# The down projection of a streaming encoder step: an early load of the first four weight slabs, another order of quarters, and sums made five steps ahead

## The chip, the cores and the metric

The kernel runs on one core of one Trainium2 chip. Its time is device microseconds of one execution; of several runs the median is given. Traces are of one profiled execution.

## The reference, cut to what matters

One encoder layer is computed for 1024 prompt tokens and 64 sample tokens: a mixer (convolution, chunked attention, short convolution), cross-attention into 256 memory tokens, and a dense MLP with squared ReLU. The change touches only the last product of the MLP:

```python
def sq_relu_mlp(xn, w_up, w_down):
    return jnp.square(jax.nn.relu(xn @ w_up)) @ w_down
# per stream, y of shape (tokens, 1024), w_up (1024, 4096), w_down (4096, 1024):
yp = yp + sq_relu_mlp(rmsnorm(yp, norm_ff[l]), w_up[l], w_down[l])
ys = ys + sq_relu_mlp(rmsnorm(ys, norm_ff[l]), w_up[l], w_down[l])
```

## The kernel before, in words

Both streams are held as one matrix of 1092 columns (1088 tokens and 4 of padding), in eight slabs `y(0)` to `y(7)` of 128 rows in the tile `Y`. Every product in float32 is made as three products of split halves: a high half (ScalarE copies into fp32r) and a low half (VectorE subtracts the high half), high by high, high by low, low by high.

The up and the down projection are each made by a seven-product scheme for a 2 x 2 block product (Strassen-like, with shared sums). In the up projection a pair p of weight slabs gives seven products (`product(q)`, q = 7 p + i, `N_PROD` = 105 of them, 24 matmuls each, line 2654); odd pairs are loaded into the raw buffer `RAWX`, even ones into `RAW`. The hidden quarters that come out are finished by VectorE (`combine`, `relu`), squared by ScalarE (`hid_square`), and written by GpSimd's queue to DRAM, with four sums and differences that GpSimd makes of them (`quads`, lines 914 to 941).

The down projection has 7 products of 16 steps, `N_STEP` = 112 steps, each again 24 matmuls (`down(n)`, line 2675). Step n = 16 ii + k needs a left operand (a 128 x 512 slab of a quarter of the weights, or a sum of quarters) and a right operand (a hidden quarter or a sum, reloaded from DRAM by SP, `right_load`, line 765). For each step ScalarE makes the high halves (`down_hi`, lines 1365 and 1367), after step n - 4 has freed the buffers, and VectorE the low halves (`down_lo`, lines 2039 and 2042). The left operands of products 0 and 1 come so:

- product 0 uses quarter A11, 16 slabs in four groups `ZA11[0]` to `ZA11[3]` of 1 MB, loaded by SP (`a11_load`, line 768) one after another once the last products of the up projection have freed their places;
- product 1 uses A21 + A22 - A11, made by VectorE in two operations per step (`down_sum`, lines 2025 and 2027). A21 is loaded in four groups of 1 MB on GpSimd's queue (line 958), each after the one before has landed. A22 is streamed on the same queue, two slabs (512 KB) at a time into two places (`stream_load`, line 660): pairs 0 and 1 ahead of A21, and from pair 2 on (steps 20 and 21 use pair 2) behind A21, each when the sums of the pair two before it have been made.

The sums for step n + 1 stand ahead of the low halves of step n in VectorE's order, and the reading out of the first finished quadrant (`down_evac(0)`, line 2058) stands after the low halves of step 17; step 16 may start on each bank pair once it has been read. GpSimd also reloads `y(0)`, `y(2)`, `y(4)`, `y(6)` (line 950), which the readout adds to, ahead of the first stream pairs; `y(0)` and `y(1)` lie where `RAWX` was. Each engine works through its instructions in order, with waits on semaphores written by hand.

Of the kernel before, what the change touches and what calls it, by code (L numbers as in the profile page):

```python
# [7 lines left out]
F32 = mybir.dt.float32  # L8
# [5 lines left out]
P = 128  # L14
# [28 lines left out]
N_PAIR = 15  # L43
N_PROD = 7 * N_PAIR
KD = 16
N_STEP = 7 * KD

IN_ORDER = [0, 2, 1, 3, 18, 20, 16, 19, 21, 17] + list(range(4, 16))

# [2 lines left out]
class Semaphores:  # L52

    def __init__(self, sem):
# [141 lines left out]
        self.t_out0 = sem("t_out0")  # L196
        self.t_out12 = sem("t_out12")
        self.a11_in = sem("a11_in")
        self.a21_in = sem("a21_in")
        self.ws_in0 = sem("ws_in0")  # L200
        self.ws_in1 = sem("ws_in1")
# [19 lines left out]
def build(nc, xT, memT, slabs, wdn, params, rbrev, ctxa, ctxc, kcT, vc, mkcT, mvc,  # L221
          o_y, o_ca, o_cc, o_k, o_v, o_kc, o_vc, o_mk, o_mv):
    ctx = ExitStack()
    with ctx:
        base = (nc.sbuf_base + 31) // 32 * 32
        TB = 4 * T
        A0, B0, Y0, W0 = base, base + 16 * TB, base + 32 * TB, base + 40 * TB
        R0 = W0 + 3 * 8192

        def at(name, shape, dt, off):  # L230
            return nc.alloc_sbuf_tensor_at(name, shape, dt, offset=off, align_bytes=16)

        def sem(name):
            return ctx.enter_context(nc.semaphore(name))
# [87 lines left out]
        TX = {i: at(f"x1{i}_scaled", [P, 4, HT], F32, B0 + 2 * i * TB) for i in (1, 3)}  # L322
        WQ = [at("wq_hi", [P, 4, 512], F32R, W0 + 8192), at("wq_lo", [P, 4, 512], F32R, W0 + 16384)]
        RAWX = at("w_raw_x", [P, 2, D], F32, Y0)
        SW = at("w_sum", [P, 4, 512], F32, Y0 + 8192)
        TMP = at("prod_tmp", [P, 3, HT], F32, Y0 + 16384)
        HST = at("hid_stage", [P, 2, SEQ + DEC], F32, Y0 + 22912)
# [13 lines left out]
        y2_d = nc.dram_tensor("y2_d", [KT, P, T], F32, kind="Internal").ap()  # L341

        def y(i):
            return Y[:, i * T:(i + 1) * T]
# [4 lines left out]
        s = Semaphores(sem)  # L349
# [249 lines left out]
        def pair_raw(p):  # L599

            return RAW if p % 2 == 0 else RAWX

        def pair_wait(e, p, half):

            if p % 2 == 0:
                e.wait_ge(w_in[half], 448 + 16 * (p // 2 + 1))
            else:
                e.wait_ge(w_inx[half], 16 * (p // 2 + 1))

        def left(p, i):  # L610

            raw = pair_raw(p)
            plain = {0: raw[:, 0, 0:512], 3: raw[:, 0, 512:1024], 6: raw[:, 1, 512:1024]}
            return plain[i] if i in plain else SW[:, {1: 0, 2: 1, 4: 2, 5: 3}[i]]

# [18 lines left out]
        W_A11, W_A12, W_A21, W_A22 = 0, 1, 2, 3  # L634
# [7 lines left out]
        def zone(Z, k):  # L642
            return Z[k // 4][:, k % 4, 0:512]

        def stream_at(ii, k):

            half = k // 2 % 2
            return RAW[:, half, (k % 2) * 512:(k % 2) * 512 + 512]

        def stream_wait(e, ii, k):  # L650

            m = STREAM[ii][0] + k // 2
            e.wait_ge(ws_in[m % 2], 16 * (m // 2 + 1))
# [9 lines left out]
        def down_left(n):  # L663

            ii, k = divmod(n, KD)
            if ii in (0, 4):
                return zone(ZA11, k)
            if ii == 1:
                return zone(ZS, k)
            return zone(ZA21, k) if ii == 2 else stream_at(ii, k)  # L670

        def down_right(x, n):
            return RR[x][n % 8 // 4][:, n % 4]

        def down_slot(n):
            return (N_PROD + n) % 4
# [16 lines left out]
        def _(sp):  # L693
# [64 lines left out]
            def right_load(n):  # L758

                ii, k = divmod(n, KD)  # L760
                if ii == 0:
                    sp.wait_ge(s.b11_out, 16 * (k + 1))
                if n >= 8:
                    sp.wait_ge(s.d_step, n - 7)
                sp.dma_start(down_right(2, n), rd[RIGHT[ii], k]).then_inc(s.r_in[n % 8], 16)

            def a11_load(z):
                sp.dma_start(ZA11[z][:, :, 0:512], wdn[W_A11 * KD + 4 * z:W_A11 * KD + 4 * z + 4]
                             .rearrange("k p c -> p k c")).then_inc(s.a11_in, 16)

            for n in range(4):
                right_load(n)
            sp.wait_ge(s.prod, N_PROD - 5)
            for n in range(4, 8):
                right_load(n)
            sp.wait_ge(s.prod, N_PROD - 4)
            a11_load(0)
            sp.wait_ge(s.a11_in, 16)
            a11_load(1)
            sp.wait_ge(s.prod, N_PROD - 2)  # L780
            sp.wait_ge(s.a11_in, 32)
            a11_load(2)
            sp.wait_ge(s.a11_in, 48)
            a11_load(3)
            for n in range(8, N_STEP):
                if n == KD:
                    sp.wait_ge(s.t_out0, 32 * KD)
# [10 lines left out]
        def _(g):  # L798
# [147 lines left out]
            for q, v in ((s.b11_out, 16 * KD), (s.b21_out, 16 * KD), (s.b22_out, 16 * KD), (s.t_out0, 32 * KD),  # L946
                         (s.t_out12, 32 * KD)):
                g.wait_ge(q, v)
            for m in (0, 2, 4, 6):
                g.dma_start(y(m), y2_d[m]).then_inc(s.y2_back, 16)  # L950
            g.wait_ge(s.sp_lo, N_PROD)
            stream_load(g, 0)
# [2 lines left out]
            for z in range(4):  # L955
                if z:
                    g.wait_ge(s.a21_in, 16 * z)
                g.dma_start(ZA21[z][:, :, 0:512], wdn[W_A21 * KD + 4 * z:W_A21 * KD + 4 * z + 4]
                            .rearrange("k p c -> p k c")).then_inc(s.a21_in, 16)
            for k in range(KD):  # L960
# [12 lines left out]
            for m in range(10, 32):  # L973
                ii, kp = {8: 3, 16: 5, 24: 6}[(m - 2) // 8 * 8], (m - 2) % 8
# [13 lines left out]
        def _(e):  # L988
# [355 lines left out]
            def hid_square(q):  # L1344

                p, i = divmod(q, 7)
                if i < 3:
                    return
                e.wait_ge(s.u_rel, 4 * p + i - 2)
                e.activation(hid_half(i), hid_half(i), ACT.Square).then_inc(s.u_sq, 1)  # L1350

            def down_hi(n):

                ii, k = divmod(n, KD)
                if n < 4:
                    e.wait_ge(s.prod, N_PROD + n - 3)
                else:
                    e.wait_ge(s.d_step, n - 3)
                if ii == 0:
                    e.wait_ge(s.a11_in, 16 * (k // 4 + 1))  # L1360
                elif ii in SUMS:
                    e.wait_ge(s.d_sum, SUMS[ii] + k + 1)
                else:
                    stream_wait(e, ii, k)
                e.activation(WQ[0][:, down_slot(n)], down_left(n), ACT.Copy).then_inc(s.d_whi, 1)
                e.wait_ge(s.r_in[n % 8], 16 * (n // 8 + 1))
                e.activation(down_right(0, n), down_right(2, n), ACT.Copy).then_inc(s.d_rhi, 1)
# [13 lines left out]
            for q in range(1, N_PROD + 5):  # L1381
# [9 lines left out]
                if q >= 5:  # L1391
                    hid_square(q - 5)
            for n in range(5, N_STEP):
                down_hi(n)

        @block.vector
        def _(e):
# [197 lines left out]
            for i in range(4, 21):  # L1595
# [5 lines left out]
                if i in (4, 7):  # L1601
                    c = (i - 4) // 3
                    e.wait_ge(s.ue_done, 4)
                    evac(i, y(4) if c == 0 else y(2))
                elif i in (5, 8):
                    c = (i - 5) // 3
# [7 lines left out]
                elif i in (6, 9):  # L1614
                    c = (i - 6) // 3
# [347 lines left out]
            def left_sum(q):  # L1963
# [4 lines left out]
                if i == 1:  # L1968
# [3 lines left out]
                    pair_wait(e, p, 1)  # L1972
                    e.tensor_tensor(SW[:, 0], a21, a22, ALU.add).then_inc(s.sp_sum, 1)
                elif i == 2:
                    e.wait_ge(s.sp_sum, 4 * p + 1)
                    e.tensor_tensor(SW[:, 1], SW[:, 0], a11, ALU.subtract).then_inc(s.sp_sum, 1)
                elif i == 4:
                    e.tensor_tensor(SW[:, 2], a11, a21, ALU.subtract).then_inc(s.sp_sum, 1)
                elif i == 5:
                    e.wait_ge(s.sp_sum, 4 * p + 2)  # L1980
                    e.tensor_tensor(SW[:, 3], a12, SW[:, 1], ALU.subtract).then_inc(s.sp_sum, 1)

# [35 lines left out]
            def down_sum(n):  # L2018

                ii, k = divmod(n, KD)  # L2020
                if ii == 1:
                    e.wait_ge(s.a11_in, 16 * (k // 4 + 1))
                    e.wait_ge(s.a21_in, 16 * (k // 4 + 1))
                    stream_wait(e, 1, k)
                    e.tensor_tensor(zone(ZS, k), zone(ZA21, k), stream_at(1, k), ALU.add).then_inc(s.s1_done, 1)
                    e.wait_ge(s.s1_done, k + 1)
                    e.tensor_tensor(zone(ZS, k), zone(ZS, k), zone(ZA11, k), ALU.subtract).then_inc(s.d_sum, 1)
                elif ii == 2:
                    e.tensor_tensor(zone(ZA21, k), zone(ZA11, k), zone(ZA21, k), ALU.subtract).then_inc(s.d_sum, 1)
                elif ii == 4:  # L2030
                    e.wait_ge(s.d_sum, 16)
                    e.tensor_tensor(zone(ZA11, k), zone(ZS, k), zone(ZA11, k), ALU.add).then_inc(s.d_sum, 1)
                elif ii == 5:
                    stream_wait(e, ii, k)
                    e.tensor_tensor(stream_at(ii, k), stream_at(ii, k), zone(ZS, k), ALU.subtract).then_inc(s.d_sum, 1)
# [39 lines left out]
            for q in range(1, N_PROD + 4):  # L2075
# [10 lines left out]
                if q >= 4:  # L2086
                    relu(q - 4)
            for n in range(4, N_STEP):
                if n + 1 < N_STEP:
                    down_sum(n + 1)  # L2090
                down_lo(n)
                if n > KD and n % KD == 1:
                    down_evac(n // KD - 1)
# [3 lines left out]
        def _(e):  # L2097
# [584 lines left out]

            for n in range(N_STEP):
                down(n)
# [62 lines left out]
```

## Time and profile before

| what | us |
|---|---|
| runs: median of 3 (lowest to highest) | 1570.93 (1570.32 to 1572.98) |
| profiled execution: its own time as the page gives it, the span from first to last instruction | 1570.8 |
| span of the profile against the median of the runs | 0.1 under it |
| TensorE busy in the span | 1531.4 (97%) |
| VectorE busy | 960.1 (61%) |
| ScalarE busy | 585.8 (37%) |
| GpSimd busy | 251.8 (16%) |

PE is TensorE's matmuls, PEld its weight loads, DVE VectorE, ACT ScalarE, POOL GpSimd, SP the engine that only issues transfers. A busy share is an average over the whole span; a change of a few steps is read where those steps stand in the timeline. In a row of the timeline the bracket gives the idle time ahead of an instruction and what ended it.

### The profile page before, as it was taken

The numbers are of one execution on the slowest core, as the hardware profiler recorded it, in microseconds if no ns is written. First come the engines' busy times: TensorE is split into PE (matmuls) and PEld (weight loads), VectorE is DVE, ScalarE is ACT, GpSimd is POOL, SyncE is SP. The second block draws the span as 40 slices with busy tenths as digits, with TensorE's granted clock in tenths as the row PEclk, the third lists the DMA queues.
The fourth block names the chain that finished last, engine by engine and source line by source line (L and its number), as shares of the span: only waits on it lengthen the run. The fifth ranks groups of instructions, "written<-read, shape, count | busy, mean of one in ns | idle before, by whom it ended". The sixth has DMA issues, their size and how long they took to land.

```text
span 1570.8 us, 26757 instructions
## 1 busy us (share of the span) xinstructions
PE 1531.4 (97%) x10962; PEld 1446.0 (92%) x10962; DVE 960.1 (61%) x1340; ACT 585.8 (37%) x1005; POOL 251.8 (16%) x330
## 2 busy tenths in 40 slices
PE   6999999999999999999999999999999999999999
PEld 6999999977678999996799999999999999999999
DVE  7745777656668543445434876666664678556653
ACT  5521031125666322135422543333333434333332
POOL 1011000001100100000000055554444311010110
PEclk9999999999999999999999999999999999999999
DMA  7425111102210534012312153333344876354563
GB/s 249 161 96 170 54 42 41 44 1 90 68 37 28 161 134 149 28 31 81 102 71 92 42 188 147 142 133 135 145 182 147 291 229 203 107 178 131 175 215 105
DMA packets 63663, 189.32 MB, mean 121 GB/s; under 512 B 7873, under 2 KB 13049, under 8 KB 63409
## 3 DMA queue, kind: packets, MB, share of 16 engines
q1 hardware_dynamic: 37904, 91.11, 17.9%
q0 software_dynamic: 25648, 96.65, 17.3%
q8 instruction: 81, 1.33, 0.3%
q14 instruction: 30, 0.24, 0.0%
HBM read 138.58 MB, written 54.12 MB: 123 GB/s over the span
## 4 chain that ended last, share of the span: by engine, by line
PE 48%; DMA 3%; DVE 2%; issue 1%; POOL 1%; ACT 1%; DVEq 0%; ACTq 0%; POOLq 0%
PE ps L2654 19%; PE ps L2675 18%; PE ps L406 6%; DMA a<-wdn 2%; PE ps L2538 2%; PE ps L2510 2%; DVE t_raw L1956 1%; DMA w_raw<-wdn 1%; DMA quads_d<-quad_sum 0%; PE ps L2520 0%; DVE t_lo L1961 0%; POOL Y L950 0%; DVE B_lo L1890 0%; DVE wq_lo L1986 0%; DVE stat_row L492 0%
## 5 line engine op out<-in xcount | busy, mean ns | idle before, releaser
L406 PE MATMUL ps<-A_hi,w_hi 128*128 128x364 f32 x768 | 174.2, 335 | 1.5 <-DVE Y L1832 1.3
L406 PE MATMUL ps<-A_hi,w_lo 128*128 128x364 f32 x768 | 169.5, 329 | 0.0
L406 PE MATMUL ps<-A_lo,w_hi 128*128 128x364 f32 x768 | 169.1, 328 | 0.0
L370 ACT ACTIVATE w_hi<-w_raw 128x1024 fp32r<-128x1024 f32 x42 | 44.2, 1058 | 295.6 <-PE ps L406 192.4
L406 PEld LDWEIGHTS ps<-A_hi,w_hi 128*128 128x128 f32 x768 | 131.1, 188 | 15.6 <-issue 15.3
L406 PEld LDWEIGHTS ps<-A_lo,w_hi 128*128 128x128 f32 x768 | 133.6, 188 | 0.0
L406 PEld LDWEIGHTS ps<-A_hi,w_lo 128*128 128x128 f32 x768 | 133.4, 188 | 0.0
L374 DVE TENSOR_TENSOR w_lo<-w_raw,w_hi 128x1024 fp32r<-128x1024 f32 x43 | 52.4, 1221 | 109.0 <-ACT w_hi L370 108.4
L2654 PE MATMUL ps<-t_hi,wq_hi 128*128 128x272 f32 x480 | 101.1, 292 | 8.3 <-DVE hid_stage L2002 4.2
L2654 PE MATMUL ps<-t_lo,wq_hi 128*128 128x272 f32 x480 | 100.9, 292 | 0.0
L2654 PE MATMUL ps<-t_hi,wq_lo 128*128 128x272 f32 x480 | 100.7, 291 | 0.0
L2675 PE MATMUL ps<-r_hi_a,wq_hi 128*128 128x272 f32 x448 | 93.3, 289 | 2.2 <-DVE r_lo_a L2042 2.2
L2675 PE MATMUL ps<-r_lo_b,wq_hi 128*128 128x272 f32 x448 | 93.6, 290 | 0.0
L2675 PE MATMUL ps<-r_hi_b,wq_hi 128*128 128x272 f32 x448 | 93.5, 290 | 0.0
L2675 PE MATMUL ps<-r_hi_b,wq_lo 128*128 128x272 f32 x448 | 93.4, 290 | 0.0
L2675 PE MATMUL ps<-r_hi_a,wq_lo 128*128 128x272 f32 x448 | 93.3, 289 | 0.0
L2675 PE MATMUL ps<-r_lo_a,wq_hi 128*128 128x272 f32 x448 | 93.2, 289 | 0.0
L2654 PEld LDWEIGHTS ps<-t_hi,wq_hi 128*128 128x128 f32 x480 | 76.6, 192 | 8.9 <-issue 8.9
L2654 PEld LDWEIGHTS ps<-t_hi,wq_lo 128*128 128x128 f32 x480 | 76.9, 192 | 0.0
L2654 PEld LDWEIGHTS ps<-t_lo,wq_hi 128*128 128x128 f32 x480 | 76.8, 192 | 0.0
L1536 DVE SCALAR_TENSOR_TENSOR conv_acc<-ua_ext,params,conv_acc 128x1118 f32<-128x1118 f32 x58 | 76.2, 1377 | 0.0
L2654 PE MATMUL ps<-A_hi,wq_lo 128*128 128x272 f32 x360 | 74.6, 288 | 0.0
(288 smaller groups left out, 3554.9 us busy)
## 6 DMA issues: line engine op xcount, KB each, us to landing
w_raw<-slabs SPq DMA_DIRECT2D x68, 512.0 KB, 3.4
quads_d<-quad_sum POOLq DMA_DIRECT2D x64, 272.0 KB, 3.2
w_raw<-wdn POOLq DMA_DIRECT2D x32, 512.0 KB, 4.1
r_raw_a<-quads_d SPq DMA_DIRECT2D x56, 272.0 KB, 3.0
r_raw_b<-quads_d SPq DMA_DIRECT2D x56, 272.0 KB, 3.0
quads_d<-hid_stage POOLq DMA_DIRECT2D x48, 272.0 KB, 2.8
Y<-xT POOLq DMA_DIRECT2D x16, 546.0 KB, 4.6
y_d<-Y POOLq DMA_DIRECT2D x16, 546.0 KB, 3.1
```

What stands on the lines that cost most here:

```text
L370: e.activation(WH[:, par], RAW[:, par], ACT.Copy).then_inc(s.w_hi, 1)
L374: e.tensor_tensor(WL[:, par], RAW[:, par], WH[:, par].bitcast(F32), ALU.subtract).then_inc(s.w_lo, 1)
L406: ins = e.matmul(PS[:, 3 * par + c, 0:CH], wt[:, wpar, w], xt[:, col:col + CH], start=(first and n == 0 and m == 0), stop=(last and n == l ...
L1536: e.scalar_tensor_tensor(CAV[:, h], UE[:, h, j:j + CAW], w, CAV[:, h], ALU.mult, ALU.add)\
L1956: e.scalar_tensor_tensor(TF[i][:, k], src, g, sub, ALU.mult, ALU.subtract).then_inc(s.t_f, 1)
L2510: ins = e.matmul(PS[:, u % 3, b * NMEM:(b + 1) * NMEM], y(2 * h + k)[:, q0:q0 + P], XKV[h][:, kk, k * NMEM:(k + 1) * NMEM], start=(k == 0) ...
L2538: ins = e.matmul(PS[:, 6 + d, 0:w], XKV[h][:, vv, v0:v0 + P], XPT[q % 2][:, k, 0:w], start=(k == 0), stop=(k == 1))
L2654: ins = e.matmul(PS[:, b + c, 0:HC], WQ[wx][:, q % 4, k * P:(k + 1) * P], right(i, xx, k, c), start=(i in (0, 1, 3) and k == 0 and m == 0) ...
L2675: ins = e.matmul(PS[:, 2 * g + c, 0:HC], WQ[wx][:, down_slot(n), g * P:(g + 1) * P], down_right(xx, n)[:, c * HC:(c + 1) * HC], start=(ii ...
```

## The change

The first four slabs of A11 are loaded once more, as one transfer, into a tile `ZE` that lies over `RAWX`, when the last low half made from `RAWX` is done; steps 0 to 3 read their left operand there. The four groups of `ZA11` are loaded in the order 1, 2, 3, 0. The reload of `y(0)`, which lies under `ZE`, moves from the front of GpSimd's loads to a place ahead of the last A21 group, with a wait for the low halves of step 3. The sums for steps 16 to 31 are made five steps ahead, not one; those of later products stay one step ahead.

```diff
--- before.py
+++ after.py
@@ -44,6 +44,7 @@
 N_PROD = 7 * N_PAIR
 KD = 16
 N_STEP = 7 * KD
+LEAD = 5
 
 IN_ORDER = [0, 2, 1, 3, 18, 20, 16, 19, 21, 17] + list(range(4, 16))
 
@@ -196,6 +197,7 @@
         self.t_out0 = sem("t_out0")
         self.t_out12 = sem("t_out12")
         self.a11_in = sem("a11_in")
+        self.a11_first = sem("a11_first")
         self.a21_in = sem("a21_in")
         self.ws_in0 = sem("ws_in0")
         self.ws_in1 = sem("ws_in1")
@@ -322,6 +324,7 @@
         TX = {i: at(f"x1{i}_scaled", [P, 4, HT], F32, B0 + 2 * i * TB) for i in (1, 3)}
         WQ = [at("wq_hi", [P, 4, 512], F32R, W0 + 8192), at("wq_lo", [P, 4, 512], F32R, W0 + 16384)]
         RAWX = at("w_raw_x", [P, 2, D], F32, Y0)
+        ZE = at("a11_first4", [P, 4, 512], F32, Y0)
         SW = at("w_sum", [P, 4, 512], F32, Y0 + 8192)
         TMP = at("prod_tmp", [P, 3, HT], F32, Y0 + 16384)
         HST = at("hid_stage", [P, 2, SEQ + DEC], F32, Y0 + 22912)
@@ -663,6 +666,8 @@
         def down_left(n):
 
             ii, k = divmod(n, KD)
+            if n < 4:
+                return ZE[:, n]
             if ii in (0, 4):
                 return zone(ZA11, k)
             if ii == 1:
@@ -770,18 +775,21 @@
 
             for n in range(4):
                 right_load(n)
+            sp.wait_ge(s.sp_lo, 7 * (N_PAIR - 1))
+            sp.dma_start(ZE[:, :, :], wdn[W_A11 * KD:W_A11 * KD + 4].rearrange("k p c -> p k c"))\
+                .then_inc(s.a11_first, 16)
             sp.wait_ge(s.prod, N_PROD - 5)
             for n in range(4, 8):
                 right_load(n)
             sp.wait_ge(s.prod, N_PROD - 4)
-            a11_load(0)
-            sp.wait_ge(s.a11_in, 16)
             a11_load(1)
             sp.wait_ge(s.prod, N_PROD - 2)
+            sp.wait_ge(s.a11_in, 16)
+            a11_load(2)
             sp.wait_ge(s.a11_in, 32)
-            a11_load(2)
+            a11_load(3)
             sp.wait_ge(s.a11_in, 48)
-            a11_load(3)
+            a11_load(0)
             for n in range(8, N_STEP):
                 if n == KD:
                     sp.wait_ge(s.t_out0, 32 * KD)
@@ -946,7 +954,7 @@
             for q, v in ((s.b11_out, 16 * KD), (s.b21_out, 16 * KD), (s.b22_out, 16 * KD), (s.t_out0, 32 * KD),
                          (s.t_out12, 32 * KD)):
                 g.wait_ge(q, v)
-            for m in (0, 2, 4, 6):
+            for m in (2, 4, 6):
                 g.dma_start(y(m), y2_d[m]).then_inc(s.y2_back, 16)
             g.wait_ge(s.sp_lo, N_PROD)
             stream_load(g, 0)
@@ -955,6 +963,9 @@
             for z in range(4):
                 if z:
                     g.wait_ge(s.a21_in, 16 * z)
+                if z == 3:
+                    g.wait_ge(s.d_wlo, 4)
+                    g.dma_start(y(0), y2_d[0]).then_inc(s.y2_back, 16)
                 g.dma_start(ZA21[z][:, :, 0:512], wdn[W_A21 * KD + 4 * z:W_A21 * KD + 4 * z + 4]
                             .rearrange("k p c -> p k c")).then_inc(s.a21_in, 16)
             for k in range(KD):
@@ -1356,8 +1367,10 @@
                     e.wait_ge(s.prod, N_PROD + n - 3)
                 else:
                     e.wait_ge(s.d_step, n - 3)
-                if ii == 0:
-                    e.wait_ge(s.a11_in, 16 * (k // 4 + 1))
+                if n < 4:
+                    e.wait_ge(s.a11_first, 16)
+                elif ii == 0:
+                    e.wait_ge(s.a11_in, 16 * (k // 4))
                 elif ii in SUMS:
                     e.wait_ge(s.d_sum, SUMS[ii] + k + 1)
                 else:
@@ -2019,7 +2032,7 @@
 
                 ii, k = divmod(n, KD)
                 if ii == 1:
-                    e.wait_ge(s.a11_in, 16 * (k // 4 + 1))
+                    e.wait_ge(s.a11_in, 64)
                     e.wait_ge(s.a21_in, 16 * (k // 4 + 1))
                     stream_wait(e, 1, k)
                     e.tensor_tensor(zone(ZS, k), zone(ZA21, k), stream_at(1, k), ALU.add).then_inc(s.s1_done, 1)
@@ -2086,7 +2099,9 @@
                 if q >= 4:
                     relu(q - 4)
             for n in range(4, N_STEP):
-                if n + 1 < N_STEP:
+                if KD <= n + LEAD < 2 * KD:
+                    down_sum(n + LEAD)
+                elif 2 * KD <= n + 1 < N_STEP:
                     down_sum(n + 1)
                 down_lo(n)
                 if n > KD and n % KD == 1:
```

## Rows read from the trace of the kernel before

**Rows 1.** The page: span, and busy time of TensorE and its weight loads.
```profile
span 1570.8 us, 26757 instructions
...
PE 1531.4 (97%) x10962; PEld 1446.0 (92%) x10962; DVE 960.1 (61%) x1340; ACT 585.8 (37%) x1005; POOL 251.8 (16%) x330
```

**Rows 2.** Waits of TensorE, 1190 to 1571 us.
```profile
engine line waited for: us in total, times, longest us
PE ps L2654 <- DVE hid_stage L2002: 4.2, 1, 4.2
PE ps L2675 <- DVE r_lo_a L2042: 2.2, 1, 2.2
```

**Rows 3.** Timeline of TensorE: start, us, work [idle before and releaser].
```profile
1213.83 0.41 PE L2654 MATMUL ps<-A_hi,wq_lo 128*128 128x272 f32 x2
...
1218.46 0.79 PE L2654 MATMUL ps<-t_hi,wq_hi 128*128 128x272 f32 x2 [4.22 <-DVE hid_stage L2002]
...
1223.94 0.42 PE L2675 MATMUL ps<-r_hi_a,wq_hi 128*128 128x272 f32 x2
...
1272.43 0.42 PE L2675 MATMUL ps<-r_hi_a,wq_hi 128*128 128x272 f32 x2
...
1283.84 0.49 PE L2675 MATMUL ps<-r_hi_a,wq_hi 128*128 128x272 f32 x2 [2.21 <-DVE r_lo_a L2042]
...
1288.29 0.59 PE L2675 MATMUL ps<-r_hi_b,wq_hi 128*128 128x272 f32 x2
```

**Rows 4.** Timeline of VectorE: start, us, work [idle before and releaser].
```profile
1185.33 0.78 DVE L1986 TENSOR_TENSOR wq_lo<-w_raw_x,wq_hi 128x512 fp32r<-128x512 f32 x1 [2.30 <-ACT wq_hi L1342]
...
1215.72 0.69 DVE L2039 TENSOR_TENSOR wq_lo<-a,wq_hi 128x512 fp32r<-128x512 f32 x1 [6.74 <-ACT wq_hi L1365]
...
1270.38 2.98 DVE L2058 TENSOR_TENSOR Y<-ps,Y 128x544 f32<-128x544 f32 x4 [1.85 <-PE ps L2675]
...
1281.04 0.69 DVE L2025 TENSOR_TENSOR s<-a,w_raw 128x512 f32<-128x512 f32 x1 [5.13 <-DMA w_raw<-wdn]
...
1283.62 0.68 DVE L2025 TENSOR_TENSOR s<-a,w_raw 128x512 f32<-128x512 f32 x1
```

**Rows 5.** Chain that ended last, 1205 to 1281 us: start, us, what.
```profile
1205.23 9.74 DMA a<-wdn
...
1225.95 1.41 POOL quad_sum L927
...
1236.08 4.25 DMA quads_d<-quad_sum
...
1241.53 2.47 issue
...
1247.00 11.71 DMA a<-wdn
...
1258.99 6.01 DMA a<-wdn
...
1265.28 6.00 DMA a<-wdn
...
1272.30 8.62 DMA w_raw<-wdn
```

**Rows 6.** Stretches: engines' busy time, granted clock, transfers' share, GB/s.
```profile
1188.00:1192.00 4.00, 4.00 (x35) 4.00 (x34) 3.54 (x6) 1.18 (x2) 0.31 (x1) 1.00 0.02 5
1220.00:1224.00 4.00, 4.00 (x20) 4.00 (x20) 2.69 (x5) 0.66 (x1) 0.54 (x1) 0.52 0.76 232
1247.00:1259.00 12.00, 12.00 (x98) 12.00 (x97) 5.19 (x9) 4.72 (x8) 0.77 (x3) 1.00 1.00 381
```

**Rows 7.** Transfer queues in 1247 to 1259: packets, MB, share of 16 engines.
```profile
q0 software_dynamic: 899, 3.37, 70.8%
q1 hardware_dynamic: 606, 1.18, 28.1%
```

**Rows 8.** Timeline of the SP queue: A11 group loads, start, us.
```profile
1205.23 21.19 SPq L768 DMA_DIRECT2D a<-wdn  x4
```

**Rows 9.** Line 768, the A11 group loads: time from issue to landing.
```profile
DMA to landing us min/median/max: 5.3/5.7/9.7
```

## The prediction

> **What bounds the kernel now.** I read the page first: TensorE is busy for 97% of the span [rows 1], so nothing but its idle time and its slow time can be won. The list of what TensorE waited for, from the last pairs of the up projection to the end, holds only two waits, 4.2 and 2.2 us [rows 2]. The TensorE timeline puts them in place [rows 3]: the idle stretch ahead of product 104 (the last of the up projection), and one ahead of step 19 of the down projection. Each is followed by slow matmuls. Product 104 and all that follows it up to step 0 takes 1223.94 - 1218.46 = 5.48 us, where steps 0 to 15 take (1272.43 - 1223.94) / 16 = 3.03 us each; step 19 takes 1288.29 - 1283.84 = 4.45. The granted clock in 1220 to 1224 is 0.52 of full speed, so 1.2 GHz [rows 6]. With the slow part, the first stop costs 4.22 + 2.45 and a little, the second 3.7.
>
> The VectorE timeline and the chain that ended last say who makes TensorE wait [rows 4, 5]. Before product 104: the load of the first A11 group, issued at 1205.23, took 9.74 us; ScalarE's first high half waited for it, VectorE's first low half waited 6.74 us for ScalarE, and the `combine` that product 104 needs stood behind it in VectorE's queue. Before step 19: VectorE's `down_sum(20)` waited 5.13 us for streamed slab pair 2, and the low halves of step 19 stood behind it. That pair is late because GpSimd's queue is a serial chain: last hidden quarter, its sums, two stores to DRAM (the second lands at 1236.08 + 4.25 = 1240.33), y loads, two stream loads, then four A21 groups one after another, 11.71, 6.01 and 6.00 us for the first three, and only then pair 2, which lands at 1280.92 [rows 5].
>
> **Early load.** Left of steps 0 to 3 now comes from a 1 MB load that SP issues once the low half of product 97 is made, at about 1186 [rows 4]. The transfers are nearly idle in 1188 to 1192 (share 0.02, [rows 6]); even the worst of the four loads of this size, 9.7 us [rows 9], lands by 1196. It is needed when product 101 ends, at 1208. So the first stop goes whole. Product 104 starts one pair after 1213.83, at 1214.08, and step 0 at 1214.08 + 3.03 = 1217.11: 6.83 us earlier than 1223.94. The four loads SP still makes of A11 (order 1, 2, 3, 0) run at 1205 to 1232 as before [rows 8, 9]; group 1 is needed for step 4's high half, at about 1220, and landing by 1215 it has 5 us in hand; groups 2 and 3 have more. So I cost the new order at nothing: the early load covers steps 0 to 3, and only a group 1 later than 1220 would cost, one for one. SP issues the last of them at about 1226, and right loads 8 to 11 stand behind it, but they are needed from 1232 on.
>
> **y(0) behind A21 group 2.** One 559 KB load leaves the front of GpSimd's chain and comes back before A21 group 3. On the way to pair 2 it is the same bytes in the same queue, so it moves the first A21 group forward and gives it back: in 1247 to 1259 this queue had 70.8 of 98.9 parts of 381 GB/s [rows 6, 7], 273 GB/s, so 2.05 us each way. Its new wait, for the low halves of step 3, is met some 40 us before.
>
> **Sums five steps ahead.** This moves no work off VectorE, it moves the waits. VectorE runs in order, and `down_sum(n + 5)` now stands ahead of the low halves of step n. `down_sum(20)`, which needs pair 2, was ahead of the low halves of step 19; it is now ahead of those of step 15. So TensorE needs pair 2 four steps, 12.1 us, sooner. Moreover the reading out of the first quadrant (`down_evac(0)`), without which step 16 can't start, stands behind step 17's low halves, and so now behind three sums that need pairs 2 and 3. The question is when pair 2 lands; call that time T.
>
> **T, step by step.** GpSimd's last chain starts when the hidden quarter of product 103 is squared, 1225.95 before [rows 5]. It moves with TensorE: 1219.12. From there to the landing of the last store it took 1240.33 - 1225.95 = 14.38 us: 1233.5. The last store now runs beside A11 group 0, which is in flight until about 1231.8 [rows 8, 9]; sharing for its whole 4.25 us would double it, not sharing would add nothing, and it overlaps for some 2.6 us: I take 1.0, so 1234.5. From that landing to the landing of A21 group 0 it took 1247.00 + 11.71 - 1240.33 = 18.38; less the one y load, 16.3: 1250.8. Groups 1 and 2 follow at 1265.28 - 1258.99 = 6.29 from issue to issue [rows 5]: 1263.4. Then y(0), group 3 and pair 2. From the landing of group 2 (1265.28 + 6.00) to that of pair 2 (1272.30 + 8.62) it took 9.64; y(0) adds 2.05; against that, right loads are issued one for each finished step, 279 KB each, and TensorE will stand still, so one or two fewer compete, 0.73 us each at 381 GB/s: I take 1.0 off. T = 1263.4 + 9.64 + 2.05 - 1.0 = 1274.1. Against TensorE's own schedule pair 2 lands as late as before (57 us after step 0), but it is wanted 12 us sooner.
>
> **The sum.** After T, VectorE makes sum 20, low halves 15, sum 21, low halves 16, sum 22, low halves 17, at 1283.62 - 1281.04 = 2.58 us a step with 0.12 to start [rows 4, 5]: 7.86. The first quarter of the readout takes 2.98 / 4 = 0.75 [rows 4] and 0.1 passes until TensorE moves. So step 16 starts at T + 8.7 = 1282.8, where it started at 1272.43 [rows 3]. Step 15 itself starts at T + 2.9 and, at the low clock, takes up to 3.03 + 2.45 = 5.5, which ends before T + 8.7: that slow time is hidden behind the readout. Before, 1288.29 - 1272.43 - 4 x 3.03 = 3.74 us were lost in steps 16 to 19; those go, since from here VectorE keeps 2.58 a step against TensorE's 3.03. The span becomes 1570.8 + (1282.8 - 1272.43) - 3.74 = 1577.4, or T + 303.3. There is a first, smaller stop: `down_sum(16)` now waits for A21 group 0 (1250.8) ahead of the low halves of step 11, wanted at 1217.11 + 11 x 3.03 = 1250.4; that stop of some 3 us and its slow steps lie before T and cost nothing more. The profile's span lies 0.1 us under the median of the runs, so I carry 1577.4 over.
>
> **Bounds.** Low: no sharing for the last store (-1.0), the 2.47 us in which GpSimd showed nothing between its y loads [rows 5] gone, one more right load missing (-0.7): T = 1269.9, span 1573.2. High: the store's flight doubled (+3.25), no right load saved (+1.0): T = 1278.4, 1581.7; were the slow matmuls not hidden behind the readout, 2.45 more, 1584.1.
>
> For an A21 load the trace shows 6.0 us [rows 5], and 5.3 at best on the other queue [rows 9]. The Trainium skill, DMA: Bandwidth & Descriptors, Anatomy of one DMA - SWDGE (gpsimd) path, fits a load issued by GpSimd as 2.0 us plus its bytes over 436 GB/s, which would be 4.4 us for this megabyte; two groups at 1.6 us less would bring T down by 3.2, and the sum to 1574.2. I go by the row, since right loads share the transfers here.
>
> **Rivals.** (a) *The queue of GpSimd runs well enough that the waits vanish*, which ends on the other side. With pair 2 in place before step 15's low halves (by 1217.11 + 15 x 3.03 - 2.9 = 1259.7) both stops are gone and the time is 1570.8 - 6.83 - 3.74 = 1560.2; it breaks even at T = 1267.5. For it: the groups go one at a time, each issued only after the one before has landed, so the transfers have room. Against it: breaking even needs 6.6 us off a chain whose three serial loads alone take 6 us each, and nothing in the change shortens them. (b) *The queue is at its best everywhere*: T as in the low bound, and groups 1 and 2 at 5.3 instead of 6.0 us: T = 1268.5 and 1571.8, no change that can be measured. The page's fit points to this side. (c) *The early load doesn't take the first stop away*, because something else holds the `combine`: then all stays 6.83 later and the time is about 1584. Against it: VectorE's 6.74 us of waiting [rows 4] names only that load.
>
> **How the numbers follow.** 0.2%, 3.1 us, is about what a measurement of this kernel can tell from no change: 1567.8 to 1574.1. My forecast has 0.70 and its own range is 1573.2 to 1584.1; (a) 0.11, spread from 1560 to 1568; (b) 0.14; (c) 0.05. The range for 8 in 10 takes in the forecast to 1583 and (b): 1570 to 1583. Of the forecast about 0.03 lies under 1574.1. So faster 0.11, same 0.17, slower 0.72.
>
> **What the profile after would show.** TensorE without idle time before product 104, and step 0 near 1217. VectorE idle for `down_sum(16)` until A21 group 0 lands near 1251, with a TensorE stop of about 3 us ahead of step 11; then VectorE idle for some 12 us on pair 2 until about 1274, and TensorE idle for about 10 us ahead of step 15; step 16 held by the readout at about 1283; no stop at step 19. Wrong would be: pair 2 landing before 1268 (the chain was not what binds), or a wait of TensorE for something other than VectorE's low halves.

## The result and the profile after

The changed kernel takes 1579.49 us (median of 5 runs, 1577.77 to 1580.49), the kernel before 1570.6 in 5 runs beside it: ratio 1.0055, interval 1.0042 to 1.0067. It is slower by half a per cent, 8.9 us between the medians. The profiled execution of the changed kernel took 1579.49 us, and its span is 1577.7, against 1570.8 before [rows 1].

TensorE's waits from 1190 us to the end, in the changed kernel (columns as in [rows 2]):

```profile
PE ps L2690 <- DVE r_lo_b L2055: 8.1, 1, 8.1
PE ps L2690 <- DVE r_lo_a L2055: 5.5, 1, 5.5
```

Both waits of before are gone, and two longer ones have come, both for low halves of the down projection. The TensorE timeline of the changed kernel shows where, and answers to [rows 3]:

```profile
1215.97 0.41 PE L2690 MATMUL ps<-r_hi_a,wq_hi 128*128 128x272 f32 x2
...
1249.00 0.41 PE L2690 MATMUL ps<-r_hi_a,wq_lo 128*128 128x272 f32 x2
1254.87 0.79 PE L2690 MATMUL ps<-r_hi_a,wq_hi 128*128 128x272 f32 x2 [5.45 <-DVE r_lo_a L2055]
...
1260.04 0.41 PE L2690 MATMUL ps<-r_hi_b,wq_hi 128*128 128x272 f32 x2
...
1268.90 0.41 PE L2690 MATMUL ps<-r_hi_b,wq_lo 128*128 128x272 f32 x2
1277.43 0.79 PE L2690 MATMUL ps<-r_hi_b,wq_hi 128*128 128x272 f32 x2 [8.13 <-DVE r_lo_b L2055]
...
1283.20 0.59 PE L2690 MATMUL ps<-r_hi_a,wq_hi 128*128 128x272 f32 x2
```

Step 0 starts at 1215.97 without a stop before it. Steps 0 to 10 run at the old pace, until 1249.4. Step 11 waits 5.45 us and then takes 5.17 (1254.87 to 1260.04) where 3.03 is usual; step 15 waits 8.13 us, starts at 1277.43 and takes 5.77; step 16, which started at 1272.43 before, starts at 1283.20. The granted clock says what the slow steps are, as in [rows 6]: about half speed, 1.2 GHz, right after each stop.

```profile
1254.00:1258.00 4.00, 3.13 (x14) 3.16 (x15) 3.93 (x8) 0.00 (x0) 0.00 (x0) 0.50 0.71 249
...
1276.00:1280.00 4.00, 2.56 (x11) 2.60 (x12) 3.96 (x8) 0.00 (x0) 0.70 (x1) 0.50 0.06 8
...
1284.00:1288.00 4.00, 4.00 (x34) 4.00 (x33) 3.97 (x7) 1.61 (x3) 0.72 (x1) 1.00 0.38 105
```

VectorE's timeline, beside [rows 4]:

```profile
1252.07 0.69 DVE L2038 TENSOR_TENSOR s<-a,w_raw 128x512 f32<-128x512 f32 x1 [12.74 <-DMA a<-wdn]
...
1274.63 0.69 DVE L2038 TENSOR_TENSOR s<-a,w_raw 128x512 f32<-128x512 f32 x1 [12.21 <-DMA w_raw<-wdn]
...
1282.34 2.61 DVE L2071 TENSOR_TENSOR Y<-ps,Y 128x544 f32<-128x544 f32 x4
```

These are `down_sum(16)`, `down_sum(20)` and the first readout. The first waits for A21 group 0 and holds the low halves of step 11; the second waits 12.21 us for pair 2 and holds those of step 15; the readout follows three sums later. And the chain that ended last, beside [rows 5]:

```profile
1217.98 1.42 POOL quad_sum L935
...
1228.10 6.63 DMA quads_d<-quad_sum
...
1235.92 2.47 issue
...
1240.87 11.11 DMA a<-wdn
...
1258.47 5.84 DMA a<-wdn
...
1265.87 8.64 DMA w_raw<-wdn
```

It no longer passes through a load of A11. It is GpSimd's queue from the last hidden quarter to pair 2, which lands at 1265.87 + 8.64 = 1274.51. The SP queue shows that the profiled execution of the changed kernel is 1.1 us ahead of that of before when the first A11 group is issued, 1204.12 against 1205.23 [rows 8]. It was so before the early load was issued: VectorE's low half of product 97 stands at 1184.21 here and at 1185.33 before [rows 4]. The SP queue:

```profile
1185.00 0.38 SPq L779 DMA_DIRECT2D a_first<-wdn  x1
...
1204.12 21.50 SPq L773 DMA_DIRECT2D a<-wdn  x4
```

The profiled executions of all the kernels here differ by up to 3.5 us at this point (1203.85 to 1207.32). So times of different executions are compared from step 0 on: pair 2 lands 58.5 us after step 0 here, 57.0 before.

### The profile page after: what moved, and what is told of

Same layout as the page of the kernel before. It is cut to its first block, busy times and chain, and to the rows that moved or that the text cites. A ratio compares the mean times of both kernels' runs of the same rounds, so it can differ in the third digit from the quotient of the medians.

```text
span 1577.7 us, 26759 instructions
## 1 busy us (share of the span) xinstructions
PE 1531.5 (97%) x10962; PEld 1446.2 (92%) x10962; DVE 960.4 (61%) x1340; ACT 585.8 (37%) x1005; POOL 252.7 (16%) x330
## 4 chain that ended last, share of the span: by engine, by line
PE 49%; DMA 2%; DVE 2%; issue 1%; POOL 1%; ACT 1%; DVEq 0%; ACTq 0%; POOLq 0%
PE ps L2669 20%; PE ps L2690 19%; PE ps L409 6%; PE ps L2553 2%; PE ps L2525 2%; DMA a<-wdn 1%; DVE t_raw L1969 1%; DMA quads_d<-quad_sum 1%; DMA w_raw<-wdn 1%; PE ps L2535 0%; DVE t_lo L1974 0%; DVE B_lo L1903 0%; DVE wq_lo L1999 0%; DVE stat_row L495 0%; POOL quad_sum L947 0%
## 5 line engine op out<-in xcount | busy, mean ns | idle before, releaser
L2690 PEld LDWEIGHTS ps<-r_hi_b,wq_hi 128*128 128x128 f32 x448 | 71.7, 191 | 8.3 <-DVE wq_lo L2052 8.3
L2690 PEld LDWEIGHTS ps<-r_hi_a,wq_hi 128*128 128x128 f32 x448 | 71.2, 191 | 5.9 <-DVE wq_lo L2052 5.6
```

The lines of the kernel that those rows point to most:

```text
L2690: ins = e.matmul(PS[:, 2 * g + c, 0:HC], WQ[wx][:, down_slot(n), g * P:(g + 1) * P], down_right(xx, n)[:, c * HC:(c + 1) * HC], start=(ii ...
```

## Experiments

The theory on trial: the early load wins what it was said to win, and the lead of five loses more, as it makes TensorE need pair 2 twelve microseconds sooner while pair 2 comes no sooner. Eleven kernels were run, each timed against the kernel before on the same chip.

| kernel | us | before beside it | ratio, interval |
|---|---|---|---|
| changed kernel | 1579.49 | 1570.6 | 1.0055, 1.0042 to 1.0067 |
| changed, LEAD = 1 | 1568.08 | 1569.31 | 0.999, 0.9981 to 1.0 |
| before, lead of five alone | 1583.34 | 1569.31 | 1.0091, 1.0075 to 1.0106 |
| changed, LEAD = 3 | 1578.8 | 1569.31 | 1.0061, 1.0047 to 1.0075 |
| changed, LEAD = 1, pair 2 first | 1570.35 | 1569.31 | 1.0011, 1.0002 to 1.002 |
| changed, pair 2 first | 1579.5 | 1571.27 | 1.005, 1.0034 to 1.0066 |
| changed, y(0) at the front | 1578.73 | 1571.27 | 1.0052, 1.0038 to 1.0065 |
| changed, LEAD = 1, y(0) at the front | 1568.66 | 1571.27 | 0.9979, 0.9969 to 0.9988 |
| the same, pairs 2 and 3 first | 1561.43 | 1571.27 | 0.9939, 0.9926 to 0.9952 |
| changed, A11 in the order 0, 1, 2, 3 | 1581.0 | 1570.76 | 1.0067, 1.0047 to 1.0087 |
| before, pairs 2 and 3 first | 1568.9 | 1570.76 | 0.9986, 0.9973 to 0.9999 |
| early load, y(0) at the front, pairs first, lead of five | 1574.21 | 1570.76 | 1.002, 1.0008 to 1.0032 |

**The lead taken out of the change, and put alone into the kernel before.** In the first, one line of the changed kernel:

```diff
-LEAD = 5
+LEAD = 1
```

> The changed kernel with the sums one step ahead again (LEAD = 1); early load, order 1, 2, 3, 0 and moved y(0) stay. Theory (the lead makes stream pair 2 due four steps sooner, and that is what costs): no stop before product 104; pair 2 lands some 58.5 to 59.5 us after step 0, as in the changed kernel; one stop ahead of step 19, of 4 to 5 us, with 1.4 to 2.5 us of slow matmuls behind it; 1566 to 1568 us, 3 to 5 us under the kernel before. Rival (the early load, its order or the moved y(0) is what costs, and the lead is harmless): about 1579 as in the changed kernel, with the stop elsewhere.

In the second, the loop of sums in the kernel before takes the changed kernel's form, and nothing else:

```diff
+LEAD = 5
...
-                if n + 1 < N_STEP:
+                if KD <= n + LEAD < 2 * KD:
+                    down_sum(n + LEAD)
+                elif 2 * KD <= n + 1 < N_STEP:
                     down_sum(n + 1)
```

> The kernel before with the sums of steps 16 to 31 made five steps ahead, and nothing else of the change. Theory: the first stop (4.2 us ahead of product 104) stays, pair 2 lands 56 to 57 us after step 0 as before, step 16 starts 8.7 us after that landing; 12 to 13 us slower than the kernel before, 1582 to 1584 us. Rival (the lead is harmless): 1570 to 1571 us, or less if it takes the stop ahead of step 19 away.

The lead alone costs 14 us, 1583.34 against 1569.31, a little over the 12 to 13 expected, and its TensorE timeline has the old first stop and the two new ones:

```profile
1218.64 0.79 PE L2657 MATMUL ps<-t_hi,wq_hi 128*128 128x272 f32 x2 [4.33 <-DVE hid_stage L2003]
...
1261.76 0.79 PE L2678 MATMUL ps<-r_hi_a,wq_hi 128*128 128x272 f32 x2 [4.09 <-DVE r_lo_a L2043]
...
1282.96 0.79 PE L2678 MATMUL ps<-r_hi_b,wq_hi 128*128 128x272 f32 x2 [7.32 <-DVE r_lo_b L2043]
...
1288.73 0.63 PE L2678 MATMUL ps<-r_hi_a,wq_hi 128*128 128x272 f32 x2
```

Pair 2 lands at 1280.04 there, 55.8 us after step 0, and step 16 starts at 1288.73, 8.7 us later, as in the changed kernel. Without the lead, the other parts of the change bring the time back to the kernel before, within the noise. So the lead is what costs. But the run with LEAD = 1 missed its own expectation: 1.2 us under the kernel before instead of 3 to 5. Its chain says why:

```profile
1262.49 6.35 DMA a<-wdn
...
1269.12 4.04 DMA Y<-y_d
...
1273.18 0.73 DVE Y L2071
```

The first readout waits for `y(0)`: it adds to the four slabs that GpSimd's queue reloads, and the change has put `y(0)` behind three A21 groups. It lands at 1273.16; VectorE stood 10.93 us at the readout, and TensorE 7.7 ahead of step 16:

```profile
PE ps L2690 <- DVE Y L2071: 7.7, 1, 7.7
```

The rival (the early load, its order or the moved y(0) is what costs) was thus right on one point that the theory had not: the moved `y(0)` brings a wait of its own, which the lead of five hides.

**A lead of three.**

```diff
-LEAD = 5
+LEAD = 3
```

> The changed kernel with LEAD = 3. Theory: pair 2 is due for step 17's low halves, and the readout of the first quadrant stands right behind these, so step 16 starts 3.6 us after pair 2's landing (8.7 in the changed kernel), but its slow matmuls (2.5 us) are no longer hidden; one stop of about 13 us ahead of step 16, none ahead of step 11; 2 to 3 us under the changed kernel, 1576.5 to 1577.5 us. Rival (a longer lead gives VectorE room, a shorter one takes it): slower than the changed kernel, over 1580 us.

1578.8 us, a little over the expected 1577.5, and with one stop:

```profile
1269.59 7.82 DMA w_raw<-wdn
...
1280.19 0.65 DVE Y L2071
...
1280.97 19.08 PE ps L2690 x133
```

Pair 2 lands at 1277.41 and step 16 starts 3.56 us later, as worked out; TensorE waited 13.8 us for the readout. But pair 2 landed 59.2 us after step 0, not 58.5. The mechanism holds; the gain over a lead of five is too small to be told from none.

**Pair 2 ahead of the last A21 group, with LEAD = 1 and with LEAD = 5.** Both have

```diff
                 if z == 3:
+                    g.wait_ge(s.s1_done, 2)
+                    stream_load(g, 2)
                     g.wait_ge(s.d_wlo, 4)
                     g.dma_start(y(0), y2_d[0]).then_inc(s.y2_back, 16)
...
-                if k % 2:
+                if k % 2 and k > 1:
```

> The changed kernel with LEAD = 1 and stream pair 2 issued ahead of the last A21 group (and of y(0)) on GpSimd's queue, once the sums of pair 0 are made. Theory (the serial chain on that queue is what makes pair 2 late): pair 2 lands 52 to 55 us after step 0, in time for step 19's low halves (54.7); no stop of TensorE from product 104 on; 1559.5 to 1562 us, 9 to 11 us under the kernel before. Rival (the transfers' rate, not the order, sets the landing): pair 2 or pair 3 or the last A21 group is late all the same, and a stop of 3 us or more shows up at steps 19 to 28; 1565 to 1568 us.

> The changed kernel (lead of five, moved y(0)) with stream pair 2 issued ahead of y(0) and the last A21 group. Theory (with the lead of five the time follows pair 2's landing, one for one): pair 2 lands some 53 us after step 0 where it landed 58.5 after in the changed kernel; step 16 starts 8.7 us after that landing, up to 2 us more if pair 3, now behind y(0) and the last A21 group, is late for sum 22; 3.5 to 5.5 us under the changed kernel, 1574 to 1576 us. Rival (the lead costs by something else, VectorE's extra work between steps or the readout's place alone): within 1 us of the changed kernel.

With LEAD = 1 the time was 1570.35 us and the expected 9 to 11 us did not come: pair 2 landed 53.0 us after step 0 and was early enough, but the same wait for `y(0)` held step 16 for 6.6 us. It is TensorE's only stop:

```profile
PE ps L2692 <- DVE Y L2073: 6.6, 1, 6.6
```

With LEAD = 5 the expectation missed too, 1579.5 us: the time is the one that the rival named. VectorE's timeline of that run shows what took pair 2's place:

```profile
1253.48 0.69 DVE L2040 TENSOR_TENSOR s<-a,w_raw 128x512 f32<-128x512 f32 x1 [13.14 <-DMA a<-wdn]
...
1270.59 0.69 DVE L2040 TENSOR_TENSOR s<-a,w_raw 128x512 f32<-128x512 f32 x1 [6.76 <-DMA w_raw<-wdn]
...
1277.80 0.69 DVE L2040 TENSOR_TENSOR s<-a,w_raw 128x512 f32<-128x512 f32 x1 [1.98 <-DMA w_raw<-wdn]
```

Pair 2 is there at 1270.5, 53.5 us after step 0 (1216.98), five sooner than in the changed kernel, and its wait is down to 6.76. But pair 3, now behind `y(0)` and the last group, lands at 1277.67, and sum 22, which needs it, holds the readout. In this profile step 16 starts at 1281.23, 64.3 us after step 0 and 3.0 sooner than in the changed kernel, but it now comes right behind a stop and takes 4.63 us instead of 3.03. So the rival's time came by a wait for a load, not by extra work of VectorE: the readout follows whichever of the two pairs holds it longer, not pair 2 alone.

**y(0) at the front again, with LEAD = 5 and with LEAD = 1.** Both have

```diff
+            g.wait_ge(s.d_wlo, 4)
-            for m in (2, 4, 6):
+            for m in (0, 2, 4, 6):
...
-                if z == 3:
-                    g.wait_ge(s.d_wlo, 4)
-                    g.dma_start(y(0), y2_d[0]).then_inc(s.y2_back, 16)
```

> The changed kernel with y(0) loaded at the front of GpSimd's loads again (with the wait for step 3's low halves, which is met by then). Theory: the bytes ahead of pair 2 are the same, so pair 2 lands within 1 us of the changed kernel's and the time is that of the changed kernel, 1578 to 1581 us, since with a lead of five the readout comes after y(0)'s landing either way. Rival (y(0)'s place is part of what makes the changed kernel slow): 3 us or more under it.

> The changed kernel with LEAD = 1 and y(0) at the front again: of the change only the early load and the order of the groups are left. Theory (with one step of lead, the moved y(0) holds the readout and with it step 16; that is the 7.7 us stop seen there): no stop ahead of step 16; pair 2 lands 58.5 to 60 us after step 0, so the stop ahead of step 19 comes back with 4 to 5 us and 1.5 to 2.5 us of slow matmuls; 2.5 to 5 us under the kernel before. Rival (the early load gains nothing that lasts, as the queue's chain sets the end whatever stands in it): within 1.5 us of the kernel before.

With a lead of five it makes no difference that the runs can tell (1.0052 against 1.0055), as expected, though in this one profile pair 2 landed 55.2 us after step 0 and the span is 1574.8; that execution is the fastest of its six. With LEAD = 1 it is 2.6 us faster than the kernel before, at the low end of what was expected, and its one stop is the old second one:

```profile
1281.10 0.79 PE L2688 MATMUL ps<-r_hi_a,wq_hi 128*128 128x272 f32 x2 [4.55 <-DVE r_lo_a L2053]
...
1286.67 0.51 PE L2688 MATMUL ps<-r_hi_b,wq_hi 128*128 128x272 f32 x2
```

Step 19 waits 4.55 us and takes 5.57, where it waited 2.21 and took 4.45 before [rows 3]. So about half of the 6.8 us that the first stop gave back, 3.5 us, goes into the second: TensorE comes sooner, and pair 2 now lands 59.3 us after step 0, where it was 57.0.

**Pairs 2 and 3 ahead of A21 groups 2 and 3.** In the last kernel above (LEAD = 1, `y(0)` at the front), and in the kernel before:

```diff
+                if z >= 2:
+                    g.wait_ge(s.s1_done, 2 * z - 2)
+                    stream_load(g, z)
...
-                if k % 2:
+                if k % 2 and k > 3:
```

> The kernel of the run with LEAD = 1 and y(0) at the front, and besides pair 2 ahead of A21 group 2, pair 3 ahead of A21 group 3 on GpSimd's queue. Theory: pair 2 lands about 47 to 50 us after step 0 and is wanted at 54.7, y(0) is there for the readout, so TensorE has no stop from product 104 to the end; 9 to 11 us under the kernel before, 1558 to 1561 us. Rival (some other transfer, A21 group 2 or 3 or a right load, comes late instead): a stop of 2 us or more between steps 20 and 31; 1562 to 1567 us.

> The kernel before with pair 2 ahead of A21 group 2 and pair 3 ahead of A21 group 3, and nothing of the change. Theory (two stops, each with its own cause): the stop ahead of product 104 stays with 4.2 us and its slow matmuls, the stop ahead of step 19 is gone; 3 to 4.5 us under the kernel before. Rival (the first stop only hides the second: with the chain no longer binding, both shrink, or neither does): 0 or 9 us and more under it.

With the early load, 1561.43 us: 0.6% faster than the kernel before, and by the medians 1.1% faster than the changed one. In its chain from step 0 to 1300 us there is nothing but matmuls:

```profile
1217.13 82.99 PE ps L2691 x658
```

Pair 2 is issued at 1262.63 and lands 4.6 us later, 50.3 us after step 0; wanted at 54.7. VectorE still waits twice, 2.52 us for pair 3 and 1.04 for pair 4. It is far enough ahead that TensorE doesn't notice, but not by much: the low halves of step 21, behind the first of these waits, are made at 1279.24, and step 21 starts at 1280.49.

```profile
1276.58 0.69 DVE L2039 TENSOR_TENSOR s<-a,w_raw 128x512 f32<-128x512 f32 x1 [2.52 <-DMA w_raw<-wdn]
...
1282.85 0.69 DVE L2039 TENSOR_TENSOR s<-a,w_raw 128x512 f32<-128x512 f32 x1 [1.04 <-DMA w_raw<-wdn]
```

In the kernel before, the same order takes the second stop away and leaves the first, 4.1 us:

```profile
PE ps L2657 <- DVE hid_stage L2005: 4.1, 1, 4.1
```

It gains 1.9 us by the medians, less than the 3 to 4.5 expected from a stop that costs 3.7 in the profile of before; the interval, 0.2 to 4.2 us, does not exclude 3.7. Each stop has its own cause: by the ratios of the two kernels the early load brings another 0.47%, 7.4 us, near the 6.8 of the first stop.

**The lead of five in the best arrangement.** One line again, LEAD = 1 to LEAD = 5 in the fastest kernel.

> The best kernel so far (early load, y(0) at the front, pairs 2 and 3 ahead of A21 groups 2 and 3, LEAD = 1; it has no stop) with LEAD = 5. Theory (the lead alone brings the stops, whatever order the loads have): pair 2 lands about 50 us after step 0 but is wanted at 42.6, pair 3 lands about 59 and is wanted at about 55; step 16 starts 58.5 to 63 us after step 0 and not 48.5; 10 to 15 us slower than with LEAD = 1, 1571 to 1577 us. Rival (with the pairs first the loads are early enough for a lead of five): 1561 to 1564 us.

12.8 us slower than with LEAD = 1 by the medians, as expected. The profiled execution is the longest of the twelve, 1577.68 us; its chain names pair 3:

```profile
1264.97 6.77 DMA a<-wdn
...
1272.03 4.38 DMA w_raw<-wdn
...
1279.97 5.03 PE ps L2691 x26
```

Pair 3 lands at 1276.41, and step 16 starts 3.56 us later, 60.8 us after step 0 (1219.17). In none of the orders tried does this queue bring the loads early enough for a lead of five.

**The A11 groups in the old order.** In the changed kernel, with the waits between the loads moved along:

```diff
+            a11_load(0)
+            sp.wait_ge(s.a11_in, 16)
             a11_load(1)
...
-            a11_load(0)
...
-                    e.wait_ge(s.a11_in, 16 * (k // 4))
+                    e.wait_ge(s.a11_in, 16 * (k // 4 + 1))
```

> The changed kernel with the four A11 groups loaded in the order 0, 1, 2, 3 again; early load, moved y(0) and lead of five stay. Theory (the order was costed at nothing): group 1 lands about 1220, some 1 us after ScalarE asks for it at step 1's end, and the low halves of step 4 have three steps in hand, so no stop of TensorE ahead of step 4; within 0.2% of the changed kernel, 1578 to 1581 us, its two stops where they were. Rival (the order is part of the gain, a late group 1 costs one for one): a stop of 1 to 6 us at step 4 or 5, and 1 to 6 us more if the stops behind it don't take it up.

TensorE has no stop at step 4 or 5, only the two known ones and 0.21 us ahead of step 16:

```profile
1253.53 0.79 PE L2690 MATMUL ps<-r_hi_a,wq_hi 128*128 128x272 f32 x2 [4.38 <-DVE r_lo_a L2055]
...
1275.50 0.79 PE L2690 MATMUL ps<-r_hi_b,wq_hi 128*128 128x272 f32 x2 [8.17 <-DVE r_lo_b L2055]
```

Ratio 1.0067, interval 1.0047 to 1.0087, against 1.0055: no difference that can be told. With the early load there, the order of the groups shows no stop of its own, and no gain or loss that six runs can tell (their profiled execution is the fastest of them).

## Why the prediction came out, step by step

Forecast 1577.4 us and slower, measured 1579.49, inside the range. The step that decides, that the lead makes pair 2 due four steps sooner and puts the readout behind three sums, is shown by taking the lead out of the changed kernel, by putting it alone into the kernel before, and by putting it into the fastest one. Other steps missed or were mis-sized, one of them out of sight in this kernel.

- *The first stop goes whole.* Yes. Step 0 is 7.97 us earlier in the profile, of which 1.1 lie before the change; 6.9 against 6.83. The early load, issued at 1185.00, took 6.1 us and had 16 in hand.
- *T, 1274.1.* Measured 1274.51, but by luck, with errors that cancel. The execution was 1.1 us early; from step 0 it is 58.5 against 57.0. The last store took 6.63 us, where 4.25 + 1.0 was taken: the sharing term was too small by 1.4. It counted A11's last group alone; but SP issued right loads 8 to 11 close behind that group, from 1225.71 to 1228.67, where they came 3 us apart before, and they too were in flight beside the store, until 1233.7 to 1236.5. From there to A21 group 0 it took 17.3 and not 16.3. From group 2's landing (1258.47 + 5.84) to pair 2 it took 10.2 and not 10.7.
- *T + 8.7 for step 16.* 1283.20 - 1274.51 = 8.69. The slow matmuls of step 15 were to end before that, after 5.5 us. They took 5.77, from 1277.43 to 1283.20: they and the readout ended together, so TensorE shows no idle time ahead of step 16, and the slow part was hidden with nothing to spare.
- *A first stop of some 3 us at step 11, harmless.* Harmless, but 5.45 us, since group 0 landed 36.0 us after step 0 and not 33.7. The stop before it being longer, step 15's idle time was 8.1 and not 10.
- *y(0) costs 2.05 us forward and back, and its new wait is met long before.* This step failed by what it left out. It asked what `y(0)` waits for, and not who waits for `y(0)`: the first readout does. In the changed kernel the readout comes at 1282.34, long after it landed, so the sum was not touched. With LEAD = 1 that wait is a stop of 7.7 us. What it costs in time is smaller and not clear of noise: with `y(0)` at the front the stop at step 19 comes back, and the ratios of the two kernels, 0.999 and 0.9979, are 1.7 us apart with intervals that overlap. It is where the misses of the two experiments came from that set LEAD to 1 and left `y(0)` where the change had put it.
- *"The profile's span lies 0.1 us under the median of the runs, so I carry 1577.4 over."* This is the term that was mis-sized. The span of the changed kernel, 1577.7, is 0.3 us from the forecast, in part by the luck just told; but an execution takes 1.8 us more than its span (1579.49 against 1577.7), so the profiled execution of before was a long one, by an estimate from this about 1572.6 against a median of 1570.6. The forecast should have said some 2 us more of difference. The kernel before with the pairs first may point the same way: without its second stop it gained 1.9 us by the medians, where the profile has 3.7, but its interval holds both.
- Rival (a) needed pair 2 to land 50.4 us after step 0 to break even; in the four kernels that keep the changed order on GpSimd's queue it landed 56.9 to 60.0 us after step 0. Rival (b), the queue at its best: the 2.47 us without a visible reason was not gone. Groups 1 and 2 kept 6.2 us from issue to issue, and group 2 took 5.84 us to land. The Trainium skill, DMA: Bandwidth & Descriptors, Anatomy of one DMA - SWDGE (gpsimd) path, gives by its fit an estimate of 4.4 us for such a load; the trace does not agree. The prediction went by the row, 6.0 us, and its size was right, but its reason, that right loads share the transfers, is not what these loads show: group 1, issued at 1252.27, landed 5.92 us later, although from 1252.9 on the trace has no packet of another queue until it landed (TensorE stood still, so no right load was issued). Rival (c) fell with the first stop.

What stays open: why `y(0)` at the front and a lead of five brought pair 2 in 55.2 us after step 0 in one profile and the changed kernel 58.5, with equal medians. One profile each can't tell it from the spread of the transfers. Open too is why a load of 1 MB alone on the queues takes 5.9 us.

## What to carry to other kernels

Making an operation earlier in an engine that works in order makes its inputs due earlier too, and everything behind it waits with it: before a lead is lengthened, look up when each input lands against when the engine would ask. When a load is moved, list who waits for it, not only what it waits for. A serial chain of loads is mended by its order, by bringing first what is wanted first, before it is mended by working ahead.

## What the runs showed of the hardware

- The runs of a kernel spread differently. On one chip the kernel before gave 1568.08 to 1574.13 us in 17 runs, the changed kernel with pair 2 first 1574.93 to 1580.47 in 6 and with `y(0)` at the front 1576.63 to 1580.77 in 6; the fastest kernel, in which TensorE waits for no transfer from 1190 us on, 1561.04 to 1561.70 in 6. That the stops behind transfers make the spread is not shown: the profiled executions differ by up to 3.5 us already when the first A11 group is issued, ahead of these stops.
- GpSimd shows a pause of 2.47 us after the first of its y loads in the kernel before [rows 5] and in the changed one, whichever y slab is first, and it is 2.47 in all thirteen profiles. It was counted as something that could vanish; its cause wasn't tried.
- The last store of 279 KB on GpSimd's queue took 3.0 to 4.3 us in the three profiles without the early load, where it runs beside right loads alone, and 6.6 to 7.6 in the ten with it (6.63 in the changed kernel, 7.18 with LEAD = 1), where SP issues a load of 1 MB and right loads 8 to 11 close together around its start. Which of these slows it was not tried apart.
